# Both gathers of the token columns placed behind the first expert's down products

## What was changed

TensorE's order becomes products 0, products 1, down 0, gather 0, gather 1, products 2, down 1. ScalarE and VectorE follow in the same order: the activation and the gated product of the second expert and the move of the first down result stand ahead of the moves of all gathered tiles. The gathers use banks 3 to 7 alone, since banks 1 and 2 are then in use by the first expert, and the buffer of the first turned tile takes another place, because the selection matrix lies where it was.

```diff
-        turned_e = [arena[:, R + 10240 + b * 512:R + 10752 + b * 512] for b in range(BODY)]
+        turned_e = [arena[:, R + 10240 + b * 512:R + 10752 + b * 512] for b in (2, 0, 1)]
...
-                plan(("gather", half, j), 1 + (KD * half + j + 5) % 7)
+                plan(("gather", half, j), 3 + (KD * half + j) % 5)
...
             silu(gu_full, 1, silu_done)
-            for j in range(0, KD, 2):
-                gathered(0, j)
             silu(gu_full, 2, silu_done)
-            for j in range(0, KD, 2):
-                gathered(1, j)
             move_turned(t_full, C_T + 1, 0, t_moved)
+            for half in range(2):
+                for j in range(0, KD, 2):
+                    gathered(half, j)
...
             for e in range(BODY):
                 begin(e, e, lambda s, back: EXPERT_BASE[s] + 16, first=e == 0)
-                if e < 2:
-                    gather(e)
+                if e == 1:
+                    for b in (1, 2):
+                        pe.wait_ge(sem(f"bank{b}_read"), BEFORE_EXPERTS[b])
+                if e == 2:
+                    for b in range(4, 8):
+                        pe.wait_ge(sem(f"bank{b}_read"), BEFORE_EXPERTS[b])
                 if e:
-                    for b in range(1, 4) if e == 1 else range(4, 8):
-                        pe.wait_ge(sem(f"bank{b}_read"), BEFORE_EXPERTS[b])
                     finish(e, e, lambda s, back: EXPERT_BASE[s] + 16, second=e == 1, third=e == 2)
+                if e == 1:
+                    gather(0)
+                    gather(1)
...
             dve.wait_ge(silu_done, 1)
             gated(hid_ready)
+            dve.wait_ge(silu_done, 2)
+            dve.wait_ge(t_full, 1 + C_T)
+            gated(hid_ready)
+            dve.wait_ge(y_full, 1)
+            move_result(y_moved)
             for half in range(2):
                 for j in range(1, KD, 2):
                     gathered(half, j)
-            with dve.Fori(1, EXPERTS) as e:
+            with dve.Fori(2, EXPERTS) as e:
                 dve.wait_ge(silu_done, e + 1)
```

## The program it belongs to

```python
def run_block(args):
    xb, e = args
    hid = jax.nn.silu(xb @ w_gate[e]) * (xb @ w_up[e])
    return hid @ w_down[e]
...
out = jnp.zeros((T + 1, D), jnp.float32).at[slot_tok].add(
    ys.astype(jnp.float32) * slot_gate[:, None])[:T]
```

## Where the time went without the edit

| what | value |
|---|---|
| median of 3 runs | 973.15 us (972.75 to 973.95) |
| profiled execution's own time | 973.52 us |
| span of its profile | 971.7 us |
| TensorE matmul busy | 912.7 us, 94% of the span |
| VectorE, ScalarE, GpSimd busy | 29%, 21%, 20% |
| moved by DMA | 286.12 MB, mean 294 GB/s |
| chain that ended last | TensorE 72%, DMA 21% (of it 19% expert up matrices) |

### Its profile

One profiled execution on the slowest core, in us unless ns is written; L12 is line 12 of the kernel. 1 busy time (PEld: TensorE's weight loads), 2 busy tenths in 40 slices (PEclk: granted clock), 3 DMA queues, 4 the chain that ended last, 5 costly groups with the idle time before them and its releaser, 6 DMA issues.

```text
span 971.7 us, 13221 instructions
## 1 busy us (share of the span) xinstructions
PE 912.7 (94%) x5184; PEld 541.9 (56%) x5184; DVE 278.7 (29%) x736; ACT 203.8 (21%) x488; POOL 190.6 (20%) x318
## 2 busy tenths in 40 slices
PE   6899998999999999988889889999999899999996
PEld 5688685554434444434334334387766548688544
DVE  2399824311011110010010010134035336260334
ACT  2354513310000000000000000032215511011540
POOL 0177400121111111111011010032002301023221
PEclk9999999999999999999999999999999999999998
DMA  9995975589999999999999999981400934402001
GB/s 371 428 428 226 409 295 190 245 322 430 428 427 428 428 428 428 426 431 428 424 429 429 427 426 425 429 358 49 173 1 2 386 145 173 164 10 87 1 1 43
DMA packets 22378, 286.12 MB, mean 294 GB/s; under 512 B 2482, under 2 KB 3250, under 8 KB 4402
## 3 DMA queue, kind: packets, MB, share of 16 engines
q1 hardware_dynamic: 21600, 283.99, 70.4%
q10 hardware_dynamic: 722, 1.33, 0.4%
HBM read 284.26 MB, written 1.05 MB: 294 GB/s over the span
## 4 chain that ended last, share of the span: by engine, by line
PE 72%; DMA 21%; DVE 2%; POOL 1%; issue 1%; ACT 1%; SPq 1%; POOLq 0%; DVEq 0%; ACTq 0%
PE bank L976 23%; DMA arena<-in_w_expert_up 19%; PE bank L1199 16%; PE bank L1216 6%; PE bank L1409 4%; PE bank L1226 3%; DMA arena<-in_w_glu 3%; PE bank L1356 3%; PE bank L1187 1%; PE bank L1542 1%; PE bank L1059 1%; PE bank L1388 1%; PE bank L1373 1%; PE bank L989 1%; PE bank L1440 1%
## 5 line engine op out<-in xcount | busy, mean ns | idle before, releaser
L1199 PE MATMUL bank<-arena 128*64 128x512 f32 x1024 | 227.8, 597 | 23.1 <-DMA arena<-in_w_expert_up 23.1
L976 PE MATMUL bank<-arena 128*128 128x256 f32 (+1 forms) x1056 | 226.5, 375 | 3.4 <-DMA arena<-in_w_glu 1.8
L976 PEld LDWEIGHTS bank<-arena 128*128 128x128 f32 x1056 | 196.3, 191 | 32.2 <-issue 4.5
L1199 PEld LDWEIGHTS bank<-arena 128*64 128x64 f32 x1024 | 79.5, 138 | 167.5 <-issue 167.3
L1216 PE MATMUL bank<-arena 128*64 128x512 f32 x512 | 116.9, 598 | 0.8 <-ACT arena L796 0.8
L1845 DVE TENSOR_TENSOR arena<-bank,arena 64x512 f32<-64x512 f32 x32 | 21.8, 683 | 279.9 <-ACT arena L792 279.9
L796 ACT ACTIVATE arena<-bank 128x512 f32<-128x512 f32 x32 | 19.1, 598 | 386.9 <-PE bank L1208 386.9
L1216 PEld LDWEIGHTS bank<-arena 128*64 128x64 f32 x512 | 34.1, 136 | 65.8 <-issue 65.8
L554 POOL COPY der<-arena 128x4 f32 (+1 forms) x30 | 5.7, 188 | 318.3 <-PE bank L1208 296.9
L1226 PE MATMUL bank<-arena 64*128 64x256 f32 x512 | 65.8, 386 | 0.8 <-DVE arena L1848 0.8
L1651 DVE SCALAR_TENSOR_TENSOR bank<-arena,par,bank 128x256 f32<-128x256 f32 x152 | 61.9, 481 | 0.6
(11 more groups left out here) (247 smaller groups left out, 807.3 us busy)
## 6 DMA issues: line engine op xcount, KB each, us to landing
arena<-in_w_expert_down SPq DMA_DIRECT2D x32, 2048.0 KB, 30.4
arena<-in_w_expert_gate SPq DMA_DIRECT2D x31, 2048.0 KB, 25.6
arena<-in_w_expert_up SPq DMA_DIRECT2D x31, 2048.0 KB, 30.1
arena<-in_w_ada SPq DMA_DIRECT2D x11, 2048.0 KB, 31.0
arena<-in_w_kv SPq DMA_DIRECT2D x4, 2048.0 KB, 15.6
arena<-in_w_in_b SPq DMA_DIRECT2D x4, 2048.0 KB, 8.1
arena<-in_w_glu SPq DMA_DIRECT2D x3, 2048.0 KB, 37.1
arena<-in_w_uq SPq DMA_DIRECT2D x4, 1152.0 KB, 14.5
```

The costliest lines, as they stand in the source:

```text
L976: mm = pe.matmul(bank[part:part + m, at:at + n], w[:, k, lo:lo + m], rhs[:, k0 + k, :], start=(k == 0), stop=(k == tiles - 1))
L1199: mm = pe.matmul(GU_BANK[half * WIN:(half + 1) * WIN, :], xw[b][:, k, :], w[:, k, :], start=(k == 0), stop=(k == KD - 1), skip_group_check ...
```

## On the chip

Slower: a run takes 0.87% more time than it did.

The changed kernel takes 981.53 us (median of 4, 979.81 to 983.17) against 973.14 us (median of 4), a ratio of 1.0087 with a 95% interval of 1.0073 to 1.0101. It is 8.4 us slower. The execution that was profiled took 983.17 us, the longest of the four, and its span is 981.2 us. The sign is the one forecast; the size is not, since 981.53 us lies 0.5 us above the forecast range of 976.8 to 981.0 us.

The account below looks back on a forecast made before the run. The prediction took the start of the unbroken expert-weight stream to bound the kernel; 1.35 + 4.0 + 0.4 = 5.75 us of later start gave 978.9 us, range 976.8 to 981.0 us.

Parts of the forecast that it names:

- The stream sets the end: Expert stage: its end depends on when the unbroken weight transfer, some 430 GB/s, starts with the sixth expert's gate matrix.
- The way named as the strongest to the other side: Slack later in the expert stage absorbs the late start; time stays at 973 us; chance within 0.2% 0.08, faster 0.03.
- The earlier refills gain nothing: Refills behind second expert's products and first down products go some 6 and 12 us earlier, only closing gaps before the stream.
- For the bank: Second expert's gate and up products wait until the vector engine has read the bank they share with the first: +1.35 us.
- for the window: Before the third expert's products, TensorE idles from the second gather's end until the third window is ready: 3.97 us.
- A third term: Around the gathers, the copy of the turned tile stands behind an activation: a few tenths, taken as 0.4 us.
- only new waits count: TensorE's work before the stream is the same in another order, so only new waits add time.

## Review

### Why the prediction missed the size

**The main cause, by its numbers.** The change makes the kernel 8.4 us slower because the unbroken transfer of expert weights, which sets the end of the expert stage, starts later. It starts with the sixth expert's gate matrix, when the third expert's gate and up products free its slot. Counted from the start of the first expert's products, this matrix was issued after 40.25 us in the kernel before and after 48.47 us with the change: 8.22 us. They consist of 1.50 us in which the second expert's products wait for the bank that all gate and up products share, 4.02 us in which the third expert's products wait for the window of tokens that GpSimd copies for them, 2.46 us by which these products are longer (9.53 instead of 7.07 us), and 0.24 us of rest. This profile is of the slowest of four executions. A second profile of the changed kernel, at the median of its runs, has 7.37 us: 1.50, 4.00, 1.61 and 0.26 us.

**The stream sets the end: right.** The prediction said that the end of the stage follows the start of this transfer. With the kernel before left alone on all compute engines, and only this issue held back by 6.1 us, the time grew by 5.5 us, from 972.71 to 978.19 us. The way named as the strongest to the other side, that the stream has slack and swallows the late start, falls with this run.

**The earlier refills gain nothing: right.** The change lets the refills behind the second expert's products and behind the first down products go earlier. They went 4.9 and 11.8 us earlier by the profile, but the matrices that they bring were all in by about 208 us, and the engines moved next to nothing until 223 us. With the second expert's products and their refill moved up alone, and the down products left in front of the third ones, the time was 973.17 us against 972.71 us, not shorter.

**The waits: two right and of the forecast size, the third not there.** For the bank 1.35 us were forecast and 1.50 measured, for the window 3.97 and 4.02. A third term of 0.4 us was to come from the copy of the turned tile, but TensorE waited 0.78 us for this copy in both kernels. The three terms forecast made 5.75 us, and the measured 8.22 us without the longer products are 5.76 us; that these agree so closely is in part luck, since the term that was not there is made up by 0.20 us on the two waits and the 0.24 us of rest.

**The step that failed: only new waits count.** The prediction held that the work is the same in another order, and so took the third expert's products over at their old length, as a term of nothing. They were not the same work at the same speed. While TensorE waited 4.02 us for the window, its granted clock fell from 1.00 to 0.50, from 2.4 to 1.2 GHz, and the first part of the products ran at half speed. That is the missing 2.46 us (1.61 us in the second profile). With eight useless products in the wait, so that TensorE stayed busy for 3.62 of the 4 us, the clock held 1.00, the products took 7.09 us behind the same window, and the time was 978.65 us: 5.6 us above the kernel before, the size that the prediction had. The changed kernel beside it took 980.62 us, with 8.68 us for these products. That median lies inside the forecast range, so the miss is a narrow one; the missing term is there in both profiles of the change. That GpSimd's work on the next window slows the products is excluded, since it ran beside them in both.

The Trainium skill, in "TensorE: Matmul & The Clock Gate", section "What's actually happening", says that "the default state is throttled, and activity releases the throttle". The traces agree: 0.50 after the idle stretch of 4.0 us, 1.00 through the same stretch filled with products. The same section of the Trainium skill says of the slow matmuls at the start of a kernel that their number differs from run to run of the same kernel. These products do not stand at a kernel's start, but they varied in the same way: they took 9.53 us in one profile of the changed kernel and 8.68 us in another.

**The profile of before gave a hint, not the term.** Near its end stood gate and up products that took 8.78 us behind a wait of 1.95 us for weights, and in the middle of them the granted clock was 0.50.

```profile
596.54 8.78 PE L1199 MATMUL bank<-arena 128*64 128x512 f32 x32 [1.95 <-DMA arena<-in_w_expert_up]
```

```profile
598.00:600.00 2.00, 2.00 (x8) 0.50 0.97 401
```

This is the very line in question, 1.7 us above its usual length, after TensorE had idled. But it is one case of fifteen: behind the other fourteen waits for weights, of 0.96 to 2.54 us, the same products took 7.09 us.

```profile
449.27 7.09 PE L1199 MATMUL bank<-arena 128*64 128x512 f32 x32 [2.54 <-DMA arena<-in_w_expert_up]
```

No wait in that profile is as long as 4.0 us. So it could show that a slower block is possible, at some 1.7 us, and not that it would come.

**What adds up.** In all kernels the median followed the distance from the start of the first expert's products to the issue of the sixth expert's gate matrix, taken from one profile each, within 1 us:

| kernel | distance, us | distance over before, us | median over that of before on the same chip, us |
|---|---|---|---|
| gathers moved, down products still in front of the third products | 41.63 | 1.4 | 0.5 |
| eight products in the wait | 46.03 | 5.8 | 5.6 |
| only the second gather behind the down products | 46.34 | 6.1 | 5.8 |
| issue alone held back | 46.38 | 6.1 | 5.5 |
| the change, run again | 47.62 | 7.4 | 7.6 |
| the change | 48.47 | 8.2 | 8.4 |
| seventeen products in the wait | 49.27 | 9.0 | 9.0 |

From this issue to the end of the span the eight profiles take 756.4 to 758.9 us, and they fall in two groups. In four (the kernel before, the change twice, eight products in the wait) the last gate and up products that wait for weights took 8.78 us, and the rest of the span 758.2 to 758.9 us; in the other four these products took 7.09 us, and the rest 756.4 to 757.0 us. The two groups lie about as far apart as the two lengths, 1.7 us; that the one causes the other is not shown by a run of its own. How much of the spread of the changed kernel's times (978.86 to 983.53 us over both sets of runs) comes from there, from the products behind the window's wait, and from the stage ahead of the experts, stays open: the profiles differ in all three.

### What to carry to other kernels

Before moving work forward to free buffers earlier, look for the transfer from which on the engines never pause, and ask what releases that one; here everything that went earlier landed ahead of an empty stretch of some 15 us. Work that stands between the products that feed other engines and the products that need their results is not ballast: the first expert's down products hid 4 us in which tiles were moved and a window made. When a change lets TensorE wait, look at what runs behind waits in the same kernel, not only at the mean of the line. Where these rows disagree (7.09 us fourteen times, 8.78 us once), or none stands behind a wait as long, put the slower length into the range.

### What was not expected of the hardware

An idle stretch of 4.0 us cost TensorE a further 1.6 to 2.5 us behind it: 8.68, 8.78 and 9.53 us for products that take 7.07 to 7.09 us, in the three profiles that have this wait unfilled. Shorter waits mostly cost nothing behind them: in the kernel before, fourteen of fifteen waits for weights, the longest of 2.54 us, were followed by products of 7.09 us. With only the second gather behind the down products, the clock fell not in the wait of 4.01 us but 1.2 us after the products had started again. The clock also fell in every profile just ahead of the experts, where TensorE waits several times in short order (1.0, 2.0 and 0.7 us between 162 and 168 us in the kernel before, and a granted clock of 0.50 from 168 to 170 us): the 32 passes for the first two windows took 5.21 us in the profile of the kernel before, and 6.75 and 5.17 us in the two of the changed one, which are profiles of one program. A float32 product of 128x256 shows as two passes and took 0.44 us (7.50 us for 17).
